# mLSTM weights and scales turned into columns by five matmuls on one stacked tile instead of twenty

### What does this kernel compute?

```python
b = jnp.cumsum(fc, -1)
dlog = jnp.where(causal, b[..., :, None] - b[..., None, :] + ic[..., None, :], -jnp.inf)
inter = b + m[..., None]
m_t = jnp.maximum(inter, jnp.max(dlog, -1))
w = jnp.exp(dlog - m_t[..., None])
s_inter = jnp.exp(inter - m_t)
qk = jnp.einsum('bhtd,bhsd->bhts', qc, kc) * w
num = s_inter[..., None] * jnp.einsum('bhvd,bhtd->bhtv', C, qc) + jnp.einsum('bhts,bhsv->bhtv', qk, vc)
den = s_inter * jnp.einsum('bhd,bhtd->bht', n, qc) + jnp.sum(qk, -1)
h = num / jnp.maximum(jnp.abs(den), jnp.exp(-m_t))[..., None]
m_new = m_t[..., -1]
wl = jnp.exp(b[..., -1:] - b + ic - m_new[..., None])
```

### What was edited?

The four rows go into one tile of 100 partitions, row k at partitions 32k to 32k+3, zero elsewhere. Row 0 (`r_w`) lies there already; two exponentials write their results there, and ScalarE gets a copy for the fourth. One matmul for each chunk has the 100 partitions of the tile as stationary operand and 16 columns of the identity as moving one, and writes 16 columns of PSUM at a stride of 20. A memset of the tile stands at the start of VectorE's program.

```diff
+        stack = rows[:, 6, :]
...
             def mlstm_columns():
                 pe.wait_ge(S("consts_in"), 16)
-                pe.wait_ge(S("ml_exps"), 5)
+                pe.wait_ge(S("ml_exps"), 6)
                 for h in range(MH):
                     mm(bank(4)[:, 12 * h:12 * h + 12], sel[:, h, :], r_dec[:, 0:12])
-                for k, r in enumerate((r_w, r_s, r_e, r_i)):
-                    for c in range(NCH + 1):
-                        n = L if c < NCH else NSAMP
-                        e = 48 + 20 * k + 4 * c
-                        last = mm(bank(4)[0:n, e:e + 4], r[:, L * c:L * c + n], ident[0:4, 0:4])
+                picks = ident[0:100, :].rearrange("p (k e) -> p k e", k=4)[:, :, 0:4]
+                for c in range(NCH + 1):
+                    n = L if c < NCH else NSAMP
+                    out = bank(4)[0:n, 48:128].rearrange("p (k e) -> p k e", k=4)[:, :, 4 * c:4 * c + 4]
+                    last = mm(out, stack[0:100, L * c:L * c + n], picks)
                 last.then_inc(S("ml_bcast"), 1)
...
-            for r in (r_s, r_w, r_dec[:, 0:12]):
-                A(r, r, ACT.Exp).then_inc(S("ml_exps"), 1)
-            A(r_e, r_m, ACT.Exp, scale=-1.0).then_inc(S("ml_exps"), 1)
+            for to, r in ((stack[32:36, :], r_s), (r_w, r_w), (r_dec[:, 0:12], r_dec[:, 0:12])):
+                A(to, r, ACT.Exp).then_inc(S("ml_exps"), 1)
+            A(stack[64:68, :], r_m, ACT.Exp, scale=-1.0).then_inc(S("ml_exps"), 1)
+            A(stack[96:100, :], r_i, ACT.Copy).then_inc(S("ml_exps"), 1)
...
-                dve.wait_ge(S("ml_exps"), 9)
+                dve.wait_ge(S("ml_exps"), 10)
...
+            V.memset(stack, 0.0)
             V.memset(keep[:, 0, 0:1], 0.0).then_inc(FREE[0], 1)
```

### What did one profiled run look like?

The page is one execution under the profiler, slowest core; times in us unless marked ns, Lnnn a source line. Parts: engine busy times, 40 slices in busy tenths (PEclk is TensorE's granted clock), DMA queues, the critical chain, the costliest instruction groups (busy, mean ns, idle before and its releaser), DMA issues.

```text
span 1708.7 us, 35265 instructions
## 1 busy us (share of the span) xinstructions
PE 1616.3 (95%) x14880; PEld 1559.2 (91%) x14880; DVE 1037.0 (61%) x1536; ACT 489.9 (29%) x717; POOL 856.6 (50%) x721
## 2 busy tenths in 40 slices
PE   7999997688998999999999999989999999999996
PEld 6999995578988999999999999977899999999996
DVE  4814886757656777776632339877677777764012
ACT  5002334510143333333320031223324333333001
POOL 4645567389114544444457757500464444444663
PEclk9989996689999999999999999999999999999998
DMA  5212230210261222222222222184222222222222
GB/s 194 74 49 75 63 112 8 75 52 3 81 238 50 85 84 86 77 83 86 74 81 89 78 71 86 49 242 147 89 92 77 86 77 83 86 77 77 83 86 86
DMA packets 50685, 149.19 MB, mean 87 GB/s; under 512 B 17552, under 2 KB 19232, under 8 KB 48416
## 3 DMA queue, kind: packets, MB, share of 16 engines
q1 hardware_dynamic: 50592, 147.91, 27.4%
HBM read 127.58 MB, written 19.13 MB: 86 GB/s over the span
## 4 chain that ended last, share of the span: by engine, by line
PE 82%; DVE 9%; issue 3%; ACT 2%; DMA 1%; POOL 1%; SPq 1%; DVEq 0%; ACTq 0%; POOLq 0%
PE PP L280 81%; DVE arena L267 5%; POOL dual_r L267 1%; SPq L545 1%; DMA w_ring<-in_w 1%; DVE rstd L267 1%; DVE arena L270 0%; DVE hT_r L270 0%; DMA xT<-in_x 0%; DMA y_scratch<-arena 0%; DVE hT L270 0%; PE PP L1732 0%; ACT arena L2234 0%; DVE arena L1029 0%; DVE rowbuf L267 0%
## 5 line engine op out<-in xcount | busy, mean ns | idle before, releaser
L280 PE MATMUL PP<-arena_r,dual_r 128*128 128x288 f32 (+1 forms) x6428 | 1113.5, 297 | 23.8 <-POOL arena_r L267 9.2
L280 PEld LDWEIGHTS PP<-arena_r,dual_r 128*128 128x128 f32 (+1 forms) x6428 | 960.5, 189 | 28.0 <-issue 13.0
L280 PE MATMUL PP<-hT_r,dual_r 128*128 128x288 f32 (+1 forms) x2176 | 645.2, 296 | 0.0
L267 POOL TENSOR_TENSOR dual_r<-w_ring,dual_r 128x1024 fp32r<-128x1024 f32 (+1 forms) x198 | 484.6, 2448 | 42.2 <-ACT dual_r L2014 23.8
L280 PEld LDWEIGHTS PP<-hT_r,dual_r 128*128 128x128 f32 (+1 forms) x2176 | 409.0, 188 | 1.3
L267 POOL TENSOR_TENSOR dual_r<-w_ring,cst 128x1024 fp32r<-128x1024 f32 (+1 forms) x104 | 195.6, 1881 | 402.4 <-PE PP L280 265.4
L270 DVE SCALAR_TENSOR_TENSOR rowbuf<-rowbuf,convp 128x592 f32<-128x592 f32 x176 | 269.2, 1529 | 91.3 <-ACT rowbuf L2040 90.8
L280 PE MATMUL PP<-arena 64*64 64x64 f32 (+9 forms) x3608 | 199.5, 252 | 30.9 <-DVE arena L267 12.8
L280 PEld LDWEIGHTS PP<-arena 64*64 64x64 f32 (+3 forms) x3608 | 175.3, 144 | 52.2 <-issue 29.4
L2014 ACT ACTIVATE dual_r<-w_ring 128x1024 fp32r<-128x1024 f32 (+1 forms) x92 | 97.2, 1057 | 343.1 <-PE PP L280 343.1
L267 DVE TENSOR_TENSOR xT<-PP,xT 128x576 f32<-128x576 f32 x32 | 24.2, 758 | 248.4 <-PE PP L280 248.4
(11 more groups left out here) (287 smaller groups left out, 1343.1 us busy)
## 6 DMA issues: line engine op xcount, KB each, us to landing
w_ring<-in_w SPq DMA_DIRECT2D x150, 512.0 KB, 3.5
w_ring<-in_w_down SPq DMA_DIRECT2D x32, 448.0 KB, 3.3
w_ring<-in_w_down SPq DMA_DIRECT2D x16, 512.0 KB, 3.5
xT<-in_x SPq DMA_DIRECT2D x8, 576.0 KB, 7.4
gy_scratch<-dual SPq DMA_DIRECT2D x1, 2304.0 KB, 8.7
dual<-gy_scratch SPq DMA_DIRECT2D x1, 2304.0 KB, 13.9
out_y<-hT SPq DMA_DIRECT2D x4, 576.0 KB
xT<-in_C SPq DMA_DIRECT2D x1, 2064.0 KB, 7.6
```

Source lines behind the costliest of these rows:

```text
L267: return eng.tensor_tensor(out, a, b, op)
L280: return nc.tensor.matmul(out, lhsT, rhs, start=start, stop=stop)
```

### How long did it take before?

| | |
|---|---|
| median of three runs | 1716.77 us (1712.9 to 1717.17) |
| the profiled execution | 1710.48 us, span 1708.7 us |
| TensorE busy, share of the span | 1616.3 us, 95% |
| VectorE, ScalarE, GpSimd busy | 61%, 29%, 50% |
| mean granted clock of TensorE | 0.965 |
| chain that ended last: PE, DVE | 82%, 9% |

### What did the forecast say?

TensorE was taken to set the pace where the change acts. Earlier copies save 4.65 us, a full clock 2.0 and 2.4 us more, 9.1 us in all; with a fall at four in ten, it forecast 1709 us, between 1704 and 1714.

### Faster or slower?

New time over old: 0.9948, so faster.

The kernel after the change takes 1706.41 us (median of nine runs, 1704.04 to 1710.74); the kernel before took 1716.18 us beside it (nine runs, 1712.37 to 1719.86). The ratio is 0.9948, with a 95% interval of 0.9933 to 0.9963, that is 6.4 to 11.5 us less.

A forecast was written before the change was run, and what follows sets the result against it.

The forecast's parts named there:

- Ten records instead of forty save about 4.65 us: Columns before the first chunk's scores: ten records take 0.94 us, VectorE's copies begin at 104.45 instead of 109.10 us.
- Sixteen columns at the price of four: Column matmuls: four or sixteen output columns should matter little, since loading 128 columns of weights dominates either way.
- The clock stays full in six cases of ten: TensorE's clock behind the columns: if full, 9.1 us saved in all; a fall was put at four in ten.
- The price of the fall: Scores and projection behind the columns: if the clock falls, about 4.65 us is left of 9.1 us; four in ten.
- The gap as its cause: New gap of about 1.5 us, TensorE waiting for VectorE after 1.9 us of small matmuls: clock may fall, four in ten.
- the prediction's sum for a full clock: Columns, scores and projection: 4.65 us from earlier copies, 2.0 us on scores, 2.4 us on projection, 9.1 us in all.
- the prediction's terms for the clock alone: Behind the columns, at full clock: scores shrink by 2.0 us and the projection by 2.4 us.
- Copy and memset off the path, and the gain carried through: ScalarE's copy (about 0.67 us) and VectorE's starting memset (about 0.5 us) cost nothing; later TensorE-bound projections keep the saving.
- The total, 1709 us: Whole kernel: 1709 us, between 1704 and 1714, with chances 0.66 faster, 0.30 within 0.3% and 0.04 slower.

### Why was the prediction right, and where its sum was not?

**The main cause.** The time fell from 1716.18 us to 1706.41 us (ratio 0.9948, 0.9933 to 0.9963) because the columns need ten TensorE records instead of forty, and the copies and scores behind them wait for the last. Counted from the first matmul of the columns, the last record ends after 2.27 us instead of 7.38 us, and VectorE's copies begin after 3.02 us instead of 7.42 us, 4.40 us sooner. With four matmuls a chunk put back on the same stacked tile, the kernel took 1715.48 us beside 1717.28 us for the kernel before (0.9995, 0.9975 to 1.0016), and the kernel after took 1709.73 us on that occasion. So the gain in the whole time comes with the count, not with stacking, the memset or where ScalarE writes. One trace of that run shows how: its copies began 5.99 us after the first matmul. The stretch from the first matmul of the columns to the first one behind the 30 projection tiles, called the stage here, took 151.15 us, against 153.09 us before and 147.68 us after; it stayed below the kernel before because the clock fell later there and for 10.2 us instead of 13.7 us.

**Ten records instead of forty save about 4.65 us: right.** 4.40 us was measured. The ten took 1.28 us, not the estimated 0.94 us: the 0.094 us a record came from counting 16 records in 1.50 us, three of which were broadcasts that had begun before. But VectorE was busy with memsets until 104.30 us, so the difference was hidden; the prediction had the copies begin at the end of these memsets.

**Sixteen columns at the price of four, since the weight load dominates: right for the weights.** At full clock a load of 128 columns of weights took 0.186 us on average with 4 partitions and 0.191 us with 100 (loads overlap). The Trainium skill says the same in "TensorE: Matmul & The Clock Gate", section "LDWEIGHTS (loading the stationary operand)": a load's time goes by the number of columns and not by the contraction height. The trace agrees.

**The clock stays full in six cases of ten: it fell in all three traces of the kernel after.** It was at half for 6.8 us each time instead of 13.7 us, and the fall began 4.7, 4.2 and 3.8 us after the first matmul, when the scores had begun (3.6 us). For a fall the prediction left 4.65 us; the stage gained 5.41 us, since less of the dense work behind the copies ran at half clock (6.8 us instead of 9.1 us, an estimated 1.1 us). The stage took 153.09 and 153.11 us in two traces of before and 147.68, 147.65 and 147.67 us in three of after.

**The price of the fall: borne out by the stage. The gap as its cause: in part.** With ten dense matmuls put into the gap in which TensorE waits for VectorE, and nothing else changed, the clock stayed at 1.00 and the stage took 144.58 us, 8.51 us less than before; the prediction's sum for a full clock was 9.1 us. That puts 4.11 us on the clock, beside 4.40 us for the earlier copies. With the copies delayed by memsets and TensorE given 38 dense matmuls meanwhile, the stage kept 3.09 us with copies 1.02 us later than before, which again makes 4.11 us; the prediction's terms for the clock alone add up to 4.4 us. Its whole time, 1715.51 us, showed no gain through a scatter of 22 us. That the gap is what lets the clock fall is shown less well. In the kernel before it fell with no gap at all, 3.4 us after the first matmul; with the 38 matmuls it fell too, for 3.4 us, although the gap was filled from its start. Filling shortened the fall in both traces and prevented it in one, and there is one trace of each.

**Copy and memset off the path, and the gain carried through: right.** The copy ended at 66.93 us, about 35 us before the columns; the memset at 1.48 us, 5 us before VectorE's first input. The 5.4 us are whole at the end of the projection.

**The total, 1709 us: nearer than its sum, and in part by luck.** The prediction weighed 9.1 us and 4.65 us. The stage gave 5.4 us each time, while the medians moved 9.8 us, and 7.6 us in a repeat on another occasion (1709.73 us beside 1717.28 us, ratio 0.9956, 0.9939 to 0.9973). The first interval begins at 6.4 us; the second, 4.6 to 10.5 us, holds 5.4 us. The 2.2 to 4.4 us beyond the stage were not traced to a cause. The clock further on moves the time by more than that: behind the stage, one execution of the unchanged kernel before took 1453.9 us and another 1469.1 us, with mean clocks of 0.91 and 0.77 between 1110 and 1200 us; three of the kernel after took 1455.0, 1454.8 and 1457.9 us. But no run shows that the change makes such falls rarer. In the repeat the mean granted clock of an execution was 0.9628 on average before and 0.9643 after. Taken as time at half clock (twice the missing share of the span) this is an estimated 127 and 122 us, and the stage by itself accounts for the difference (13.7 us instead of 6.8 us). Whether the rest is chance stays open.

### What carries over to other kernels?

Where rows are turned into columns with a small identity, try fewer matmuls, since here their count and not the columns each puts out set the time: stack the rows on partitions 0, 32, 64 and 96 of one tile and pick them all with one matmul. Measure such a change over the stage it acts in, because here two executions of one kernel differ by 15 us elsewhere, more than the change is worth. Look at the granted clock behind every thin stretch on TensorE: here ten dense, useless matmuls in a wait of 1.34 us bought 3.1 us in the one trace taken, too little to show in the whole time.

### What was not expected of the hardware?

A TensorE whose records fill the time is not safe from a lower clock. In the second trace of the kernel before, TensorE's stretches show it busy for the whole of 2.00 us, with a mean clock of 0.68:

```profile
104.00:106.00 2.00, 2.00 (x14) 0.68 0.00 0
```

The matmuls of that stretch use 4 partitions and 4 columns. The Trainium skill, in "TensorE: Matmul & The Clock Gate", section "Loop structure matters more than you think", names back-to-back matmuls as what keeps the clock up and long waits for a DMA between them as what lowers it; here back-to-back matmuls were not enough.

The fall can also come after the thin stretch is over. With 38 dense matmuls on TensorE behind the ten records, from 103.61 us on, and VectorE's copies held back meanwhile, the clock was down from about 104.8 us (mean 0.70 from 104 to 106) to about 108.2 us (0.63 from 106 to 109). It cost the path nothing, since the path was then VectorE's, and it was full again when the scores began at 110.44 us. Here the filled time took the slow stretch in place of the work behind it.
